# Prompt attention in twelve 512-column pieces, eight of them placed between the differential sample units

**Trace summary.** The page is one execution under the profiler, slowest core; times in us unless marked ns, Lnnn a source line. Parts: engine busy times, 40 slices in busy tenths (PEclk is TensorE's granted clock), DMA queues, the critical chain, the costliest instruction groups (busy, mean ns, idle before and its releaser), DMA issues.

```text
span 1496.7 us, 19251 instructions
## 1 busy us (share of the span) xinstructions
PE 1311.9 (88%) x7180; PEld 506.3 (34%) x7181; DVE 470.9 (31%) x806; ACT 207.1 (14%) x495; POOL 123.2 (8%) x155
## 2 busy tenths in 40 slices
PE   8699987885697999999999999999999999999994
PEld 5245443443444322222222232223222222223231
DVE  1044343436455121222223112221222322221225
ACT  1133333324412000000000000000000000000001
POOL 2012233300000000000000000000000000000000
PEclk9999996776596999999999899999999979999997
DMA  8548588682214999999999999799999999999991
GB/s 344 218 156 338 215 338 334 261 325 93 86 45 160 410 418 417 415 418 417 419 416 415 418 418 418 277 400 416 416 418 418 417 368 411 418 418 417 416 415 42
DMA packets 99939, 508.03 MB, mean 339 GB/s; under 512 B 10893, under 2 KB 11021, under 8 KB 65082
## 3 DMA queue, kind: packets, MB, share of 16 engines
q1 hardware_dynamic: 85522, 431.14, 71.4%
q0 software_dynamic: 14240, 76.03, 13.0%
q10 hardware_dynamic: 136, 0.28, 0.1%
HBM read 501.91 MB, written 5.24 MB: 339 GB/s over the span
## 4 chain that ended last, share of the span: by engine, by line
PE 53%; DVE 6%; DMA 4%; SPq 3%; ACT 1%; issue 1%; ACTq 0%; DVEq 0%; POOLq 0%; POOL 0%
PE psum L1802 28%; PE psum L1832 17%; PE psum L1772 6%; DMA arena<-in_w_gate_up 4%; SPq L259 3%; PE psum L1822 1%; DVE arena L1952 1%; ACT arena L1886 1%; DVE arena L1953 1%; DVE arena L1956 1%; DVE arena L1960 1%; PE psum L1781 1%; PE psum L1853 0%; DVE arena L2013 0%; DVE arena L2010 0%
## 5 line engine op out<-in xcount | busy, mean ns | idle before, releaser
L1802 PE MATMUL psum<-arena 128*64 128x512 f32 x2112 | 477.7, 599 | 4.4 <-DMA arena<-in_w_gate_up 2.2
L1923 DVE SCALAR_TENSOR_TENSOR arena<-psum,arena 128x1024 f32<-128x1024 f32 (+2 forms) x132 | 128.1, 1010 | 591.4 <-PE psum L1772 591.0
L1832 PE MATMUL psum<-arena 128*64 128x512 f32 x1056 | 273.7, 678 | 22.7 <-ACT arena L1886 22.7
L1802 PEld LDWEIGHTS psum<-arena 128*64 128x64 f32 x2112 | 145.9, 137 | 325.1 <-issue 311.6
L1832 PEld LDWEIGHTS psum<-arena 128*64 128x64 f32 x1056 | 82.2, 154 | 193.3 <-issue 162.1
L1772 PE MATMUL psum<-arena 64*128 64x512 f32 (+1 forms) x396 | 107.5, 632 | 0.9 <-ACT arena L1890 0.9
L1884 ACT ACTIVATE arena<-arena 128x512 f32<-128x512 f32 x33 | 20.8, 631 | 579.7 <-DVE arena L1952 579.7
L1743 POOL COPY small_i<-small_i 128x1 int32 (+1 forms) x34 | 6.2, 181 | 1049.6 <-PE psum L1764 888.6
L548 PE MATMUL psum<-arena 128*128 128x512 f32 x128 | 66.6, 655 | 10.6 <-DMA arena<-in_w_in 7.0
L1117 DVE STREAM_TRANSPOSE arena<-arena 128x1024 f32<-128x1024 f32 x64 | 74.9, 1216 | 0.3 <-DVE arena L1144 0.2
L1952 DVE TENSOR_SCALAR arena<-psum 128x512 f32<-128x512 f32 x33 | 22.9, 694 | 136.3 <-PE psum L1802 136.3
(11 more groups left out here) (235 smaller groups left out, 933.5 us busy)
## 6 DMA issues: line engine op xcount, KB each, us to landing
arena<-in_w_gate_up SPq DMA_DIRECT2D x256, 1024.0 KB, 16.3
arena<-in_w_down SPq DMA_DIRECT2D x128, 1024.0 KB, 13.7
arena<-in_w_in SPq DMA_DIRECT2D x12, 1024.0 KB, 7.3
arena<-in_w_out SPq DMA_DIRECT2D x4, 1024.0 KB, 9.4
out<-arena SPq DMA_DIRECT2D x12, 256.0 KB, 2.0
arena<-in_x_prompt SPq DMA_DIRECT2D x4, 512.0 KB, 4.6
arena<-in_b_gate_up ACTq DMA_DIRECT2D x68, 4.0 KB
arena<-in_ln_g SPq DMA_DIRECT2D x2, 512.0 KB, 6.2
```

Source lines behind the costliest of these rows:

```text
L1802: ins = nc.tensor.matmul(psum[64 * h:64 * h + 64, n, :], x_k, slot[k][:, col:col + 512], start=False, stop=(k == KD - 1))
L1832: ins = nc.tensor.matmul(psum[64 * h:64 * h + 64, 4, :], h_k, slot[s][:, col:col + 512], start=(k == 0), stop=(k == KD - 1))
L1923: ins = nc.vector.scalar_tensor_tensor(out=r, in0=psum[0:nt, banks[h]:banks[h] + at_once, :], scalar=item_gate[0:nt, b, col], in1=r, op0=A ...
```

**Old kernel.**

| what | value |
|---|---|
| time, median of 3 runs | 1494.76 us (1490.73 to 1497.49) |
| the profiled execution, its own time | 1498.86 us |
| its span | 1496.7 us |
| PE busy | 1311.9 us (88%) |
| DVE busy | 470.9 us (31%) |
| ACT busy | 207.1 us (14%) |
| POOL busy | 123.2 us (8%) |
| moved by DMA | 508.03 MB, 339 GB/s over the span |

**Task.**

```python
def stick_breaking(q, k, v, q_pos, k_pos):            # 8 heads of 64
    z = einsum("bqhd,bkhd->bhqk", q, k) * 64 ** -0.5
    mask = k_pos < q_pos
    log_1m = where(mask, log_sigmoid(-z), 0.0)
    log_rest = cumsum(log_1m, axis=3, reverse=True) - log_1m
    w = where(mask, exp(log_sigmoid(z) + log_rest), 0.0)
    return einsum("bhqk,bkhd->bqhd", w, v)

def differential(q, k, v, q_pos, k_pos, lam, slopes):  # 4 heads, two score maps each
    z = einsum("bqhcd,bkhcd->bchqk", q, k) * 64 ** -0.5
    z = where(k_pos <= q_pos, z - slopes * (q_pos - k_pos), -1e30)
    p = softmax(z, axis=-1)
    return einsum("bhqk,bkhe->bqhe", p[:, 0] - lam * p[:, 1], v)

def layer(x, past):
    proj = x @ w_in                                    # (1024, 3072)
    mixed = concat(stick_breaking(...), rms_norm(differential(...)) * 0.8)
    x = layer_norm(2 ** 0.25 * x + mixed @ w_out)
    return layer_norm(2 ** 0.25 * x + top_4_of_32_experts(x)), new keys and values
```

**Modification.** The six prompt units become twelve pieces of 512 score columns, one PSUM bank each. A piece is a block of 128 queries and either four maps (stick-breaking and the differential first block) or two (differential second block). Pieces 0 to 7 are placed in the loops of the eight differential sample units, one each, in the two side banks that the projection no longer uses; each is scored in one unit and turned and mixed in the next. Pieces 8 to 11 follow the last sample unit, in the banks of the sample scores. Stick-breaking pieces now form sigmoid(-z) and sigmoid(z) on ACT and scan products on DVE, instead of the chain of absolute value, Exp, Ln and a scan of sums; the mask is added by a matmul. The copies of the mixed result go from DVE to ACT. In the differential units PE scores the next unit's two halves between the steps of the present unit instead of ahead of them, and the DVE order changes. The halves of w_in go to five places at first, the two added ones being the slots of the second value buffer, so the values of unit 1 are gathered later.

```diff
--- before.py
+++ after.py
...
@@ -212,7 +212,16 @@
         value_runs = [a[n][0].rearrange("n (s r) h d -> (n s) (r h d)", r=2) for n in ("cache_sb_v", "cache_diff_v")]
         at_slots = lambda s: ring[:, s * SLOT:(s + 2) * SLOT]
         K_raw, V_raw = [at_slots(s) for s in (0, 4, 8)], [at_slots(s) for s in (2, 6, 10)]
-        w_half = [slot[8 + n].rearrange("p (k n) -> p k n", k=4) for n in range(3)]
+        w_half = [slot[n].rearrange("p (k n) -> p k n", k=4) for n in (8, 9, 10, 6, 7)]
...
@@ -287,14 +296,16 @@
         cols = room(64)
         one, neg_max, total, factor, coef, neg_lam, lam_e = (
             cols[:, 0:1], cols[:, 1:9], cols[:, 9:17], cols[:, 17:25], cols[:, 25:26], cols[:, 26:27], cols[:, 27:29])
-        wT = [room(8 * P, at=xT_at + 3 * PAST + n * 8 * P).rearrange("p (k r) -> p k r", k=8) for n in range(2)]
-        soft, stick, prob = (room(PAST, at=xT_at + n * PAST) for n in range(3))
+        p_keep = room(513, at=xT_at)
+        p_weights = ([room(512, at=xT_at + 513 + n * 512) for n in range(2)]
+                     + [room(512, at=att_at + n * 512) for n in range(4)])
+        p_turned_w = ([room(512, at=xT_at + 513 + 1024)] + [room(256, at=att_at + 2048 + n * 256) for n in range(4)])
         pick_run = room(5 * P, at=w_at)[0:DEC_B + 1, :]
         pages = cols[:, 32:48]
         lam_in, lam_tmp = w_past[0][:, 0:4 * HD], w_past[1][:, 0:4 * HD]
         Z = [psum[:, 0:2, :].rearrange("p b c -> p (b c)"), psum[:, 2:4, :].rearrange("p b c -> p (b c)")]
         W_BANK, O_BANK = 4, 6
...
@@ -313,18 +324,35 @@
 
             return psum[:, 2 * (u % 2) + h, 0:KEYS_Q]
 
-        units = [(0, 0, 0, 8), (1, 0, 0, 8), (0, 1, 0, 4), (1, 1, 0, 4), (0, 1, 4, 4), (1, 1, 4, 4)]
-
-        def place_head(nh, h):
-
-
-            return (h % 2) * (nh // 2) + h // 2
+        PIECES = ((0, 0, (0, 2, 4, 6)), (0, 0, (1, 3, 5, 7)), (0, 1, (0, 2)), (0, 1, (1, 3)), (0, 1, (4, 6)), (0, 1, (5, 7)),
+                  (1, 0, (0, 2, 1, 3)), (1, 0, (4, 6, 5, 7)), (1, 1, (0, 1)), (1, 1, (2, 3)), (1, 1, (4, 5)), (1, 1, (6, 7)))
+        BESIDE, FIRST_DIFF = 8, 6
+        def piece_bank(p):
+            return SIDES[p % 2] if p < BESIDE else p - BESIDE
+        def piece_weights(p):
+            return p_weights[p % 2 if p < BESIDE else p - BESIDE + 2]
...
@@ -348,11 +376,11 @@
                 def load_halves(first, end):
 
                     for i in range(first, end):
...
-                            half_used(i - 3)
+                        if half_before(i) is not None:
+                            half_used(half_before(i))
                         n, second = divmod(i, 2)
-                        sp.dma_start(w_half[i % 3], w_in[512 * second:512 * second + 512, n * 512:(n + 1) * 512].rearrange(
-                            "(k p) n -> p k n", p=P)).then_inc(w_half_loaded[i % 3], 16)
+                        sp.dma_start(w_half[half_at(i)], w_in[512 * second:512 * second + 512, n * 512:(n + 1) * 512].rearrange(
+                            "(k p) n -> p k n", p=P)).then_inc(w_half_loaded[half_at(i)], 16)
...
@@ -374,14 +402,14 @@
                 for b in (2, 0, 1):
...
+                load_halves(0, 5)
                 sp.dma_start(tab[:, P:], consts[:, P:CONST_W]).then_inc(tab_loaded, 16)
                 for i, n in enumerate(("lambda_q1", "lambda_k1", "lambda_q2", "lambda_k2")):
                     sp.dma_start(lam_in[:, i * HD:(i + 1) * HD], a[n].to_broadcast([P, HD])).then_inc(lam_loaded, 16)
...
                 rows_out(0, "keys0")
                 rows_out(0, "sample_k")
-                load_halves(5, 7)
+                load_halves(7, 8)
                 rows_out(0, "keys1")
...
@@ -459,7 +487,11 @@
                 def values(u):
 
                     v = before_in_buffer(u)
-                    if v is not None:
+                    if u == 1:
+                        side, count = nth(0, "keys1")
+                        pool.wait_ge(side_done[side], count)
+                        pool.wait_ge(w_half_used, 2)
+                    elif v is not None:
...
@@ -473,12 +505,11 @@
                 keys(0)
                 values(0)
                 keys(1)
-                values(1)
                 keys(2)
                 for u in range(N_UNITS):
                     if u + 3 < N_UNITS:
                         keys(u + 3)
-                    if 2 <= u + 1 < N_UNITS:
+                    if u + 1 < N_UNITS:
                         values(u + 1)
 
...
@@ -626,8 +658,8 @@
                     if h == 0 and u >= 2:
                         pe.wait_ge(z_used, u - 1)
                         pe.wait_ge(w_copied, u - 1)
-                        if UNITS[u - 2][0]:
-                            pe.wait_ge(factor_ready, UNITS[u - 2][1] + 1)
+                    if h == 1 and u >= 2 and UNITS[u - 2][0]:
+                        pe.wait_ge(factor_ready, UNITS[u - 2][1] + 1)
                     if y:
...
@@ -722,91 +754,115 @@
...
+                def score_piece(p):
+                    y, qb, maps = PIECES[p]
+                    bank, width, n = piece_bank(p), 128 * (qb + 1), len(maps)
+                    if p < 2:
+                        pe.wait_ge(side_copied[0], len(FIRST_SIDE) + len(SECOND_SIDE))
+                        pe.wait_ge(side_copied[1], len(FIRST_SIDE) + len(SECOND_SIDE))
+                    elif p < BESIDE:
+                        pe.wait_ge(p_stored, p - 1)
+                    elif p < BESIDE + 2:
+                        pe.wait_ge(w_copied, N_UNITS - 1)
+                        pe.wait_ge(factor_ready, DEC_B - 1)
+                    else:
+                        pe.wait_ge(w_copied, N_UNITS)
+                        pe.wait_ge(factor_ready, DEC_B)
+                    if y == 0:
+                        mask = const["pneg"][:, 256 - width:256].rearrange("p (o k) -> p o k", o=1).to_broadcast([P, n, width])
+                        nc.tensor.matmul(psum[:, bank, :], ident, mask, start=True, stop=False)
+                    for h, hh in enumerate(maps):
+                        r = slice(64 * (hh % 2), 64 * (hh % 2) + 64)
+                        if y and h == n // 2:
+                            ins.then_inc(p_even, 1)
+                            pe.wait_ge(p_even, p - FIRST_DIFF + 1)
+                        ins = nc.tensor.matmul(psum[:, bank, h * width:(h + 1) * width],
+                                               qkT[r, 2 * y, hh // 2, qb * P:(qb + 1) * P],
+                                               qkT[r, 2 * y + 1, hh // 2, 0:width], start=(y == 1),
+                                               stop=(y == 1 or h == n - 1))
+                    ins.then_inc(p_scored, 1)
+                def turn_piece(p):
+                    pe.wait_ge(p_w, p + 1)
+                    for c in range(4 // (1 + PIECES[p][0])):
+                        ins = nc.tensor.transpose(psum[:, piece_bank(p), c * P:(c + 1) * P],
+                                                  piece_weights(p)[:, c * P:(c + 1) * P], ident)
+                    ins.then_inc(p_turned, 1)
+                def mix_piece(p):
+                    y, qb, maps = PIECES[p]
+                    bank, nkb = piece_bank(p), qb + 1
+                    pe.wait_ge(p_copied, p + 1)
+                    for h in range(len(maps) // (1 + y)):
+                        for kb in range(nkb):
+                            if y == 0:
+                                r = slice(64 * (maps[h] % 2), 64 * (maps[h] % 2) + 64)
+                                v = v_new[:, kb, maps[h] * HD:(maps[h] + 1) * HD]
+                            else:
+                                r = slice(0, P)
+                                v = v_new[:, kb, 512 + maps[h] // 2 * P:512 + (maps[h] // 2 + 1) * P]
+                            at = (h * nkb + kb) * P
+                            ins = nc.tensor.matmul(psum[r, bank, h * P:(h + 1) * P], v, piece_turned(p)[:, at:at + P],
...
-                for u in range(N_UNITS + 2):
...
+                for u in range(DEC_B):
+                    score_unit(u, 1)
+                    score_unit(u + 1, 0)
                     if u >= 2:
                         turn_rows(u - 2)
                     between_units(5 * u)
                     between_units(5 * u + 1)
-                    if now:
-                        join_quarters(u)
-                    if before:
+                    join_quarters(u)
+                    if u:
                         mix_values(u - 1, (0, 1))
                     between_units(5 * u + 2)
-                    if now:
-                        spread_joined(u)
-                    if before:
+                    spread_joined(u)
+                    if u:
                         mix_values(u - 1, (2, 3, 4))
                     between_units(5 * u + 3)
-                    if now:
-                        turn_weights(u)
-                    if before:
+                    turn_weights(u)
+                    if u:
...
-                score(0)
```

(224 more changed lines are left out.)

194 lines of the change are left out of this document (29 added, 165 removed).

**Estimate beforehand.** It took the expert weights, at about 417 GB/s, to hold the kernel from 400 us on, and an unsaturated chain before. Sum: 1494.8 - 50 + 8 - 3 = 1450 us, 8 times in 10 between 1436 and 1467.

**Outcome.** The kernel now needs 3.4% less time.

The changed kernel takes 1446.38 us (median of 9 runs, 1438.44 to 1460.78) against 1496.61 us (median of 10) for the kernel before. The ratio is 0.9662, 95% interval 0.9631 to 0.9693: 3.4% faster; the ratio leaves out one slow run of the changed kernel, 1460.78 us. The profiled execution took 1451.16 us, with a span of 1449.3 us.

What follows compares the result with a forecast made beforehand.

Steps and rivals of the forecast that it cites:

- The prompt's 62 us as a serial chain that can be taken off the path: Between last sample mix and output projection: no engine full, a chain; the change removes 62 us, adds a tail, taking 50 away.
- a tail (what follows the last sample unit) of 12 us: Behind the last sample unit: four pieces pipelined on DVE take 12 us, some 3 beneath the last mix, 3 more to drain.
- One us for each piece beside a unit, 8 in all: In the differential units: eight pieces fit idle engine time, but in-order DVE and ACT put 1 us a unit on the chain.
- a clock that fuller work might hold: In the differential units: fuller work may keep PE's granted clock above 0.66 to 0.79; pieces need 21 us at low clock.
- Everything behind moves by the same amount: From 400 us on: expert weights hold the kernel at about 417 GB/s, so an earlier handover moves everything behind it equally.
- the way to the other side: Differential units: each piece wholly on its unit's chain, about 8 us, 66 for eight; near 1511 us; slower by over 0.5%: 0.01.
- 3 us from two more places for w_in: At the w_in loads: two added places save perhaps 3 of the 7 us that PE waits for w_in.
- the prediction's 50 - 8 + 3 = 45 us: Whole kernel: 50 us off the prompt's chain, 8 back for pieces in the units, 3 saved at w_in.

**Why the prediction was right.**

**The main cause.** Eight of the twelve pieces of the prompt's attention now run in time that TensorE, ACT and DVE left idle in the differential sample units. From the mix of unit 6 to that of unit 14 TensorE was busy 89.4 of 118.1 us, DVE 48.6 and ACT 35.5, and they are now busy 110.1, 65.5 and 64.8 of 124.3. So the stretch from the last sample mix to the first load for the output projection shrinks from 62.6 to 7.2 us, that load comes 43.4 us earlier (400.6 to 357.2), and everything behind it keeps its length (1096.1 and 1092.1 us). With all pieces put back behind the units the kernel took 1510.15 us; with four of them beside, 1473.88; with all eight, 1446.38. With the new orders of TensorE and DVE in the kernel before, and no piece moved, it took 1488.89 us and the stretch stayed at 62.8. The first four pieces moved beside the units took 32.0 us off the stretch, 8.0 us each (82.7 to 50.7).

**The prompt's 62 us as a serial chain that can be taken off the path: right.** The prediction replaced them by a tail (what follows the last sample unit) of 12 us, four pieces at 3 us of DVE time and 3 to drain. Measured are 7.2 us behind the last sample mix, and 7.6 more ahead of it: the last interval between two mixes is 5.8 us before the change and 13.4 after, since the tail's four scores stand in front of that mix. Together that is 14.8 us. One detail could account for the excess of 2.8 us. Before the change the score matmuls of 64 rows alternated from map to map between the two halves of the partitions; in the four pieces of the tail the map of one half comes first and a wait separates it from the map of the other half. Eight such matmuls of 256 columns, before the change and after, both at a granted clock of 0.50 (1.2 GHz):

```profile
361.77 2.08 PE L762 MATMUL psum<-arena 64*128 64x256 f32 x8
```
```profile
338.55 3.85 PE L780 MATMUL psum<-arena 64*128 64x256 f32 x8
```

The tail has two such rows, so by these two lines the separation costs some 3.5 us, an estimate. The stick-breaking pieces beside the units lost the alternation too, since the maps of one piece all lie in one half: four such matmuls take as long as eight did before.

```profile
279.29 2.07 PE L780 MATMUL psum<-arena 64*128 64x256 f32 x4
```

In the Trainium skill, "TensorEngine Tiling (Array Packing)", section Key Properties, tiles of the array are tied to partitions and can work in parallel; the two rows of eight agree, with a factor of 1.85. Before the change the maps of the two halves also went to different PSUM banks, while a piece has one bank, and no run parts the order from the bank.

**One us for each piece beside a unit, 8 in all: near in this execution, and in part luck.** From the mix of unit 6 to that of unit 14 the kernel takes 118.0 us before and 124.3 after, 6.3 us for the eight pieces. But with w_in in three places, and the units and pieces the same, this stretch took 111.4 us, 6.7 less than before the change, at a mean granted clock of 0.94 instead of 0.81 (0.74 before); and without any piece, with the new orders alone, it took 113.4. Against that last kernel the eight pieces thus cost 10.9 us at 0.81 and took nothing, 2.0 us less, at 0.94. The prediction had named both parts, the idle time and a clock that fuller work might hold. Windows of single units show how it comes about (stretch and length in us; busy time and instructions of PE, PEld, DVE, ACT and POOL; granted clock, DMA share, GB/s). Before the change, a unit without a piece:

```profile
279.00:292.80 13.80, 11.51 (x132) 6.05 (x132) 6.68 (x12) 4.68 (x18) 3.75 (x4) 0.75 0.66 261
```

and two units with a piece in one execution of the changed kernel:

```profile
261.60:274.40 12.80, 11.66 (x146) 7.16 (x142) 8.37 (x15) 9.51 (x25) 5.38 (x5) 1.00 0.93 333
274.40:291.50 17.10, 16.35 (x146) 9.47 (x142) 8.45 (x15) 9.30 (x25) 3.75 (x4) 0.70 0.51 206
```

At a granted clock of 1.00 (2.4 GHz) a unit with its piece takes 12.8 us, less than the unit without; PE's busy time is nearly the same although it has more matmuls, since each takes less time at the higher clock. At 0.70 the same instructions take 17.1 us. The profiled execution with three places for w_in had the five intervals up to the mixes of units 9 to 13 at 1.00, 12.6 to 13.1 us each, and ended 13 us earlier (span 1436.5).

**Everything behind moves by the same amount: right, but not shown to be for the reason given.** The prediction said that the kernel is held there by the expert weights, whose loads run at about 417 GB/s. What the rows show is an even balance: from 500 to 900 us of the kernel before TensorE is busy 93 to 94% and the chain that ended last runs almost wholly through it and the steps between its matmuls, while the loads wait for places that it frees; at the same time DMA is busy throughout. Which of the two holds the stretch was not tried, and the forecast does not hang on it.

**The new orders of TensorE and DVE: the step that was missing.** The prediction gave them no term and took the idle time as open to the pieces. It is not open under the old orders. With the old orders of TensorE and DVE and the pieces in place the kernel took 1474.82 us, 28 more than changed, though the orders alone, without pieces, bring only 0.4% (1488.89 us). This is the way to the other side that the prediction named, each piece on its unit's chain, at less than half the price: the stretch from the mix of unit 6 to that of unit 14 then takes 143.9 us instead of 118.0 before the change, 3.2 us a piece and not 8. With TensorE's order alone put back the kernel took 1510.27 us, near the 1511 that the prediction gave for that way, but by another mechanism for the most part: 35 of the 55 us that the units lose are gone when DVE's order goes back too, so they are the mismatch of the two orders. The total came out right in part because the change had taken care of a step that the prediction left out.

**3 us from two more places for w_in: no run shows them.** With three places the kernel took 1441.78 us, a ratio of 0.9668 against 0.9662, and unit 0's mix started at the same time within 0.1 us. TensorE's 7.0 us wait for w_in became a 6.1 us wait for DVE, which was itself waiting for four small rows of lambda, issued behind five halves instead of three (DVE took them up at 40.97 us instead of 28.71).

**The sum by the traces.** The tail gives 55.4 us (62.6 to 7.2), the units take back 13.9 (123.8 to 137.7), the work before them is 1.9 us shorter, and the output projection's first matmuls at the full clock save 3.0, together 46.4; the spans differ by 47.4. The 1.9 us are there at the mix of unit 0 already (108.31 to 106.41) and are no gain of w_in: the other kernels put that mix at 106.39 and 106.57 us with three places and at 107.16 to 108.56 with five. Against the prediction's 50 - 8 + 3 = 45 us the parts err both ways (55.4 - 7.6 = 47.8 us from the chain, about 6 for the pieces, nothing from w_in, 3.0 at the output projection that had no term), and that they nearly cancel is luck.

**What to carry to other kernels.**

A stage in which all engines are half idle is a chain. It can be taken off the path by laying its pieces beside another chain, and the price there may be a small part of what it cost alone (6.3 us in the units in this execution, against 47.8 off the tail). Idle time there is not simply open: look whether the in-order queues of all engines involved let the host's own steps go first. Put the independent work of the host (here the next unit's scores) between its dependent steps when guests are let in (28 us here), and change the orders of two engines together: one alone cost 64 us. When a wait for a DMA is removed by issuing more loads early, look at what was queued behind them.

**What the runs showed of the hardware that was not expected.**

- The same unit, instruction for instruction, ran at a granted clock of 1.00 in 12.8 us and at 0.70 in 17.1 us in one execution, the slower ones with PE 96% busy. Eight of the changed kernel's nine runs lie between 1438 and 1457 us, and the lower the mean granted clock, the longer the run (0.937 in the shortest, 0.919 in the longest of these); the ten runs of the kernel before lie within 1491 to 1501. The Trainium skill, "TensorE: Matmul & The Clock Gate", section What's actually happening, says that "the default state is throttled, and activity releases the throttle". The trace agrees in the chain that followed the units before the change, where TensorE was busy half of the time and the clock was 0.50 to 0.61. But the busy share of a stretch does not tell its clock. In the last unit of the changed kernel PE counts as busy nearly throughout at 0.51, the lower level, and in the tail right behind it, busy 4.53 of 7.20 us, it has 1.00 (windows; length, busy PE, PEld, DVE, ACT, POOL, then granted clock, DMA share, GB/s):

```profile
336.60:350.00 13.40, 13.17 (x99) 7.08 (x95) 7.66 (x20) 5.39 (x19) 0.00 (x0) 0.51 0.44 169
350.00:357.20 7.20, 4.53 (x41) 3.39 (x38) 4.04 (x14) 3.41 (x10) 0.00 (x0) 1.00 0.73 291
```

  What let the clock rise in one unit and not in the next was not tried.
- A piece that raises TensorE's load can cost it no time: 11.5 us of PE time in a unit without a piece at 0.75, 11.66 us with a piece at 1.00. That the piece itself brings the higher clock is not shown, since units with a piece ran at 0.70 too.
